# A two-block float32 network: the delta net's keys and queries in one stationary operand, and the first block's second layer on 512 tokens

**Profile.** The page is one execution under the profiler, slowest core; times in us unless marked ns, Lnnn a source line. Parts: engine busy times, 40 slices in busy tenths (PEclk is TensorE's granted clock), DMA queues, the critical chain, the costliest instruction groups (busy, mean ns, idle before and its releaser), DMA issues.

```text
span 2721.5 us, 47174 instructions
## 1 busy us (share of the span) xinstructions
PE 2570.0 (94%) x18455; PEld 2265.6 (83%) x18455; DVE 1164.2 (43%) x2143; ACT 978.7 (36%) x1744; POOL 1325.2 (49%) x790
## 2 busy tenths in 40 slices
PE   8979999999997999999899899999999989999999
PEld 7957999999994999999878688788766567788887
DVE  6874422124586432122567644201588812320210
ACT  4344422223445342222445422332456542321221
POOL 4762766567575276556744320132211155564562
PEclk9998999999998899999989989999999999999999
DMA  5210222322220122232313100221111142232322
GB/s 159 78 47 16 79 92 79 100 79 83 95 78 32 32 82 85 81 108 73 98 49 120 34 2 3 69 86 62 55 61 49 47 163 93 66 104 93 93 93 77
DMA packets 175676, 203.89 MB, mean 75 GB/s; under 512 B 6436, under 2 KB 160647, under 8 KB 175255
## 3 DMA queue, kind: packets, MB, share of 16 engines
q1 hardware_dynamic: 172176, 199.57, 22.7%
q10 hardware_dynamic: 3334, 2.06, 0.3%
HBM read 193.23 MB, written 8.39 MB: 74 GB/s over the span
## 4 chain that ended last, share of the span: by engine, by line
PE 75%; POOL 5%; DVE 5%; issue 5%; ACT 4%; POOLq 2%; DVEq 2%; DMA 1%; ACTq 1%; SPq 0%
PE ps L737 17%; PE ps L738 17%; PE ps L739 17%; PE ps L1610 7%; PE ps L988 4%; POOL wlo L2944 4%; POOLq L2989 2%; PE ps L1487 1%; ACT p_slc L2102 1%; PE ps L1432 1%; ACTq L2104 1%; ACT p_t L2159 1%; PE ps L1467 1%; POOL conv L2987 1%; PE ps L1211 1%
## 5 line engine op out<-in xcount | busy, mean ns | idle before, releaser
L2944 POOL TENSOR_TENSOR wlo<-wraw,whi 128x1024 fp32r<-128x1024 f32 x364 | 877.5, 2433 | 884.2 <-ACT whi L1694 884.0
L737 PE MATMUL ps<-hn_hi,whi 128*128 128x264 f32 (+1 forms) x2752 | 889.7, 323 | 22.8 <-POOL wlo L2944 9.8
L738 PE MATMUL ps<-hn_lo,whi 128*128 128x264 f32 (+1 forms) x2752 | 879.4, 320 | 0.0
L739 PE MATMUL ps<-hn_hi,wlo 128*128 128x264 f32 (+1 forms) x2752 | 877.8, 319 | 0.0
L737 PEld LDWEIGHTS ps<-hn_hi,whi 128*128 128x128 f32 x2752 | 523.4, 190 | 61.3 <-issue 19.3
L739 PEld LDWEIGHTS ps<-hn_hi,wlo 128*128 128x128 f32 x2752 | 522.6, 190 | 36.0
L738 PEld LDWEIGHTS ps<-hn_lo,whi 128*128 128x128 f32 x2752 | 523.4, 190 | 31.7
L1694 ACT CAST whi<-wraw 128x2048 fp32r<-128x2048 f32 x182 | 346.7, 1905 | 556.3 <-PE ps L739 380.8
L737 PE MATMUL ps<-ff_hi,whi 128*128 128x264 f32 x704 | 201.1, 286 | 4.1 <-POOL wlo L2944 4.1
L739 PE MATMUL ps<-ff_hi,wlo 128*128 128x264 f32 x704 | 200.4, 285 | 0.0
L738 PE MATMUL ps<-ff_lo,whi 128*128 128x264 f32 x704 | 200.0, 284 | 0.0
(11 more groups left out here) (486 smaller groups left out, 4226.6 us busy)
## 6 DMA issues: line engine op xcount, KB each, us to landing
wraw<-in_w_in SPq DMA_DIRECT2D x54, 1024.0 KB, 5.2
wraw<-in_w_gate_up SPq DMA_DIRECT2D x44, 1024.0 KB, 5.1
wraw<-in_w_up SPq DMA_DIRECT2D x16, 1024.0 KB, 5.5
wraw<-in_w_down SPq DMA_DIRECT2D x16, 1024.0 KB, 4.9
wraw<-in_w_out SPq DMA_DIRECT2D x12, 1024.0 KB, 5.0
wraw<-in_w_down SPq DMA_DIRECT2D x16, 768.0 KB, 4.6
wraw<-in_w_down SPq DMA_DIRECT2D x16, 640.0 KB, 4.3
gate_dram<-gate_out SPq DMA_DIRECT2D x16, 256.0 KB, 2.0
```

The costliest lines, as they stand in the source:

```text
L737: nc.tensor.matmul(dst, whi[:, slot, c:c + P], rhs_hi, start=start, stop=False)
L738: nc.tensor.matmul(dst, whi[:, slot, c:c + P], rhs_lo, start=False, stop=False)
L739: return nc.tensor.matmul(dst, wlo[:, slot, c:c + P], rhs_hi, start=False, stop=stop)
L2944: last = nc.gpsimd.tensor_tensor(wlo[:, slot, part], wraw[:, slot, part], whi[:, slot, part].bitcast(F32), ALU.subtract)
```

**Old kernel.**

| | before |
|---|---|
| time, median of 3 | 2720.17 us |
| the profiled execution's own time | 2723.61 us |
| its span | 2721.5 us |
| TensorE busy, matmuls | 2570.0 us (94%), 18455 |
| VectorE busy | 1164.2 us (43%) |
| ScalarE busy | 978.7 us (36%) |
| GpSimd busy | 1325.2 us (49%) |
| mean granted TensorE clock | 0.967 |

**Task.**

```python
for l in range(2):
    ...
    h = h + jnp.concatenate([attn_out, conv_out], axis=-1) @ w_out[l]
    hn = rmsnorm(h, norm2_g[l])
    gate, up = jnp.split(hn @ w_gate_up[l], 2, axis=-1)
    h = h + (jax.nn.silu(gate) * up) @ w_down[l]
h = rmsnorm(h, final_g)
return h[:, N_META:]
```

```python
def step(state, inp):
    qd, ke, u_c, w_c, qk_c, gl = inp
    v_new = u_c - jnp.einsum('bhcd,bhde->bhce', w_c, state)
    o = jnp.einsum('bhcd,bhde->bhce', qd, state) + jnp.einsum('bhij,bhje->bhie', qk_c, v_new)
    state = state * gl[..., None, None] + jnp.einsum('bhcd,bhce->bhde', ke, v_new)
    return state, o
```

**Modification.** The second layer's output projection works on the 512 real tokens in halves of 256, and its feed-forward on the same tokens in one fill of 512 columns (one bank) in place of two of 264; VectorE, ScalarE and GpSimd follow with pieces of that size. To tell the layers apart, the loop over the layers is unrolled on every engine. In the delta net a new tile `keys_queries` holds, for each head and chunk, 64 columns of keys and 64 of queries; one matmul with the state gives both products, the keys' in the half of the partitions where the `v_tok2` product is added, the queries' in the other half. GpSimd copies the queries there once a tile, piece banks alternate between 4 and 6, and `dw` and `dvn` move to another place, so that one wait of the DMA queue for `oa_done` goes.

```diff
-        dw_t = put("dw_t", [P, DN_HEADS, 2, CHUNK], wraw_at)
-        dvn = put("dvn", [P, DN_HEADS, P], wraw_at + 4096)
-        dw_last = put("dw_last", [P, DN_HEADS, 2, CHUNK], work + 16384)
-        dvn_last = put("dvn_last", [P, DN_HEADS, P], work + 16384 + 4096)
+        keys_queries = put("keys_queries", [P, DN_HEADS, 2, P], scratch)
+        dvn = put("dvn", [P, DN_HEADS, P], scratch + 8192)
...
+        def piece_bank(k):
+            return 4 + 2 * (k % 2)
...
+        HALVES = [(j, j // 2, HALF * (j % 2), HALF, 1) for j in range(4)]
+        WHOLES = [(2 * oc + 1, oc, N_META, SEQ, 2) for oc in range(2)]
+
+        def ff_parts(l):
+            return WHOLES if l == DEPTH - 1 else HALVES
+
+        def out_tokens(l, f):
+            n = SEQ // 2 if l == DEPTH - 1 else HALF
+            a = N_META + n * (f % 2) if l == DEPTH - 1 else n * (f % 2)
+            return slice(a, a + n), n
...
-            with sp.Fori(0, DEPTH) as l:
+            for l in range(DEPTH):
...
             for j in range(4):
-                if j == 2:
-                    sp.wait_ge(oa_done, 12)
                 if j == 3:
                     sp.wait_ge(sq_o_ready, 2)
...
-                        for j in range(4):
-                            oc, half = j // 2, j % 2
+                        for j, oc, a, w, count in parts:
...
                             for k in range(KD):
-                                last = product(ps[:, bank, 0:HALF], s, k, oc,
-                                               hn(hn_hi, k, HALF * half, HALF),
-                                               hn(hn_lo, k, HALF * half, HALF), k == 0, k == KD - 1)
-                            last.then_inc(products_done, 1)
+                                last = product(ps[:, bank, 0:w], s, k, oc, hn(hn_hi, k, a, w), hn(hn_lo, k, a, w),
+                                               k == 0, k == KD - 1)
+                            last.then_inc(products_done, count)
...
             def new_values(k, t, ch, g):
...
+                pe.wait_ge(queries_ready, t + 1)
                 pe.wait_ge(state_ready, max(2, k + 1))
-                if k:
-                    pe.wait_ge(vn_ready, k)
-                    pe.wait_ge(oi_ready, k)
+                if k >= 2:
+                    pe.wait_ge(oi_ready, k - 1)
                 for j in range(HG):
                     hh = HG * g + j
-                    nc.tensor.matmul(ps[r, 4, tile(j)], dx_t[t % 2][r, hh, :], v_tok2[r, t, hh, :],
+                    nc.tensor.matmul(ps[:, piece_bank(k), tile(j)], keys_queries[:, hh, ch, :], state[:, hh, :],
                                      start=(j == 0), stop=False, skip_group_check=True)
                 for j in range(HG):
                     hh = HG * g + j
-                    last = nc.tensor.matmul(ps[r, 4, tile(j)], dw_of(t)[:, hh, ch, :], state[:, hh, :],
+                    last = nc.tensor.matmul(ps[r, piece_bank(k), tile(j)], dx_t[t % 2][r, hh, :], v_tok2[r, t, hh, :],
                                             start=False, stop=True, skip_group_check=True)
                 last.then_inc(vn_done, 1)
-                for j in range(HG):
-                    hh = HG * g + j
-                    last = nc.tensor.matmul(ps[r, 6, tile(j)], qkv[:, hh, P * t + CHUNK * ch:P * t + CHUNK * (ch + 1)],
-                                            state[:, hh, :], start=True, stop=True)
-                last.then_inc(oi_done, 1)
...
                 for ch in range(2):
-                    last = nc.scalar.mul(dw_of(t)[:, :, ch, :], blocks_of(ch, 0, DN_HEADS), -1.0)
+                    last = nc.scalar.mul(keys_queries[:, :, ch, half_rows(ch)], blocks_of(ch, 0, DN_HEADS), -1.0)
                 last.then_inc(dw_ready, 1)
...
                         for j, oc, a, w, count in ff_parts(l):
                             pool.wait_ge(gate_act, l * GLUS + i * 4 + (8 + ff_at + j + 1))
-                            nc.gpsimd.tensor_tensor(glu_gate[:, j, :], glu_gate[:, j, :],
-                                                    rstd_rows[:, HALF * (j % 2):HALF * (j % 2 + 1)], ALU.mult
-                                                    ).then_inc(gate_rows, 1)
+                            g = glu_piece(glu_gate, l, j, oc, w)
+                            nc.gpsimd.tensor_tensor(g, g, rstd_rows[:, a:a + w], ALU.mult).then_inc(gate_rows, count)
...
+            def queries(t):
+
+                if t == 0:
+                    pool.wait_ge(x2_moved, 16)
+                    pool.wait_ge(silu_done, DN_HEADS + 2)
+                else:
+                    pool.wait_ge(vn_done, 4 * t)
+                for ch in range(2):
+                    own = slice(P * t + CHUNK * ch, P * t + CHUNK * (ch + 1))
+                    last = nc.gpsimd.tensor_copy(keys_queries[:, :, ch, half_rows(1 - ch)], qkv[:, 0:DN_HEADS, own])
+                last.then_inc(queries_ready, 1)
...
             for t in range(NT2):
                 first_inverse(t)
+                queries(t)
                 if t + 1 < NT2:
                     decay_parts(t + 1)
                 end_keys(t)
```

More of the change, by code:

```diff
@@ L448, in hybrid_blocks @@
         vn_done = sem("vn_done")
-        oi_done = sem("oi_done")
+        queries_ready = sem("queries_ready")
         vn_ready = sem("vn_ready")
@@ L782, in _, with glu_pair @@
             last.then_inc(lam_step, 1)
-            with pe.Fori(0, DEPTH) as l:
+            for l in range(DEPTH):
                 first = l * PANELS_L
-                def glu_pair(n, glu_at, hn_at, p=0, idx=None, adds=None):
+                def glu_pair(n, glu_at, hn_at, p=0, idx=None, adds=None, parts=HALVES):
                     for s in range(2):
@@ L794, in glu_pair @@
                                 pe.wait_ge(hn_ready, hn_at + (k + 1))
-                                for j in range(4):
-                                    a = HALF * (j % 2)
+                                for j, oc, a, w, count in parts:
                                     if k == 0 and adds is not None:
                                         pe.wait_ge(h_added, adds + j)
-                                    last = product(ps[:, j, 0:HALF], 0, k, j // 2, hn(hn_hi, k, a, HALF),
-                                                   hn(hn_lo, k, a, HALF), k == 0, k == KD - 1)
+                                    last = product(ps[:, j, 0:w], 0, k, oc, hn(hn_hi, k, a, w),
+                                                   hn(hn_lo, k, a, w), k == 0, k == KD - 1)
                                     if k == KD - 1:
-                                        last.then_inc(products_done, 1)
+                                        last.then_inc(products_done, count)
                                 if k == 5:
@@ L811, in glu_pair @@
                                 pe.wait_ge(gate_scaled, l * GLUS + (4 + j - 1))
-                            if idx is not None and s and j == 2:
+                            if idx is not None and s and j >= 2:
                                 pe.wait_ge(rms_ready, idx + 1)
@@ L970, in out_fill @@
                 def out_fill(f):
-                    half, j, oc = f % 2, f // 8, f // 2 % 4
+                    j, oc = f // 8, f // 2 % 4
+                    own, w = out_tokens(l, f)
                     if f % 8 == 0:
@@ L982, in out_fill @@
                         if k0:
-                            x_hi, x_lo = (hn(x, k0 + k, HALF * half, HALF) for x in (hn_hi, hn_lo))
+                            x_hi, x_lo = (hn(x, k0 + k, own.start, w) for x in (hn_hi, hn_lo))
                         else:
[L985 to L988, removed]
+                            x_hi, x_lo = (x[:, k, own] for x in (att_hi, att_lo))
+                        dst = ps[:, wo_bank(f), 0:w]
+                        for i, (wt, x) in enumerate(((whi, x_hi), (whi, x_lo), (wlo, x_hi))):
+                            last = nc.tensor.matmul(dst, wt[:, j % 2, c:c + P], x, start=(k == 0 and i == 0),
                                                     stop=(k == 3 and i == 2))
@@ L1066, in _ @@
                                 pe.wait_ge(w_split, first + at + bb * 4 + (2 * b + s + 3))
-                                for j in range(4):
-                                    oc, half = j // 2, j % 2
+                                for j, oc, a, w, count in ff_parts(l):
                                     if s == 0:
@@ L1073, in _ @@
                                         kf = s * n // 2 + k
[L1074 to L1077, removed]
+                                        last = product(ps[:, 4 * b + j, 0:w], s, k, oc, ff_hi[:, kf, a:a + w],
+                                                       ff_lo[:, kf, a:a + w], kf == 0, kf == n - 1)
+                                    if s == 1:
+                                        last.then_inc(products_done, count)
+                                    elif j == 3:
                                         last.then_inc(products_done, 1)
@@ L1261, in state_products @@
```

(72 more changed lines are left out.)

24 lines of the change are left out of this document (12 added, 12 removed).

**Outcome.** The edit saved 1.1% of the run time.

The changed kernel takes 2690.17 us (median of 4 executions, 2686.47 to 2694.1) against 2720.5 us for the kernel before in the same comparison (2718.91 to 2723.67): a ratio of 0.9893, 95% interval 0.9876 to 0.9909, or 30 us less. In a second comparison, beside its parts, the same kernel took 2698.16 us against 2722.76: 0.9908, interval 0.9887 to 0.9929, or 25 us less. The profiled execution after (span 2684.7 us, time 2686.47) is the shortest of the four.

A forecast was written before the change was run, and what follows sets the result against it. What the change acts on was taken as bound by TensorE, not its feeders. Feed-forward 18 us, output projection about 1 and delta net 10 sum to 29 us: 2691 us, between 2676 and 2708.

The forecast's parts named there:

- The feed-forward, forecast 18 us: Second layer's gate, up and down matmuls: 3168 of 264 columns become 1584 of 512, 384 us to 366.
- all on the path: Second layer's feed-forward: the whole 18 us of TensorE matmul time saved shortens the kernel.
- The output projection, forecast 1 us: Second layer: its 384 output matmuls lose 8 of 264 columns, about 1 us.
- The delta net, forecast 13 us net of which 10 were counted: Delta net: separate query product goes, 15.5 us; the wider key product gives back 2.6 us.
- bared waits: Delta net: shorter TensorE work between pieces exposes some waits for ScalarE and VectorE; 10 of 13 us counted.
- the discount: Delta net: 13 us net counted as 10, for exposed waits on ScalarE and VectorE.
- The unrolled layers, forecast nothing: Loop over the layers, unrolled on every engine: priced at nothing.
- The way to slower, 2740 us: GpSimd lags, TensorE waits 1 us at 38 panels; delta net waits 5 us in 4 tiles; slower 0.03.

The follow-up runs named there:

- its parts: Change taken apart, against the kernel before (2722.76 us): layers unrolled only 2714.01 us; unrolled with merged delta net 2712.79; unrolled with 512-column fills 2700.85.
- the one with separate products: Change with the delta net's separate query product put back, layers unrolled and 512-column fills kept: 2700.85 us, ratio 0.9919; with filler 2684.45 us, 0.9867.

**Why the prediction was right, and where only its sum was.**

The change made the kernel 25 to 30 us faster, in two comparisons (ratios 0.9893 and 0.9908); 2691 us was forecast and 2690.17 measured. The main cause is the second layer's feed-forward in fills of 512 columns: 15.3 us of it. Unrolling the loop over the layers, priced at nothing, gave 4 to 10 us. The delta net's stage is 4 to 10 us shorter in three profiles of the change's form than the mean of three with the old one, and in the medians of the kernels with and without it the part is 1 to 3 us. That the sum came so close is in part luck: the delta net gave less than forecast and the unrolling more. The mechanism was right where most of the gain is: TensorE sets the pace, and a matmul costs what its starts in a full stretch show.

**The feed-forward, forecast 18 us.** The cost per matmul was read from starts in a full window, 0.121 us for 264 columns and 0.231 for 512. It held: TensorE's busy time in the stage fell by 18.1 us, from 388.8 to 370.7. The step that failed is "all on the path": 2.8 us came back as idle time of TensorE (5.8 us against 3.0), with four waits for a weight panel's low half in place of two. The stage went from 391.8 us to 376.4 or 376.5 in every kernel that has fills of 512 columns, and with the delta net put back as it was, the kernel took 2700.85 us against 2714.01 with unrolling alone, 13 us apart. The Trainium skill, page "TensorE: Matmul & The Clock Gate", section "Wait — 56ns, not 53.3ns?", gives the start-to-start time of a warm matmul as its columns at 2.4 GHz and some 2.5 ns. By that, two of 264 columns would cost 225 ns and one of 512 would cost 216, an estimate of 9 ns a pair where this trace shows 11; the trace's own steps of 121 and 231 ns lie above it for these split float32 operands.

**The output projection, forecast 1 us.** Its second half of matmuls spans 22.4 us after against 23.1 before; twice that difference is 1.4.

**The delta net, forecast 13 us net of which 10 were counted, the rest lost to bared waits.** The work was sized well: the queries' product of 0.97 us left each of 16 pieces, the merged one takes 1.09 us where the keys' took 0.92, and one wait of 1.3 us went. That is 15.5 - 2.7 + 1.3 = 14.1 us, and with the clock at 1.00 in both kernels the stage measured 165.3 against 179.3 us, 14.0. The step that failed is the reason and size of the discount. No wait was bared: TensorE's other waits in the stage are the same before and after. The granted clock took about half of the gain: 0.90, 0.88 and 0.86 in three profiles of the merged product against 0.93, 0.93 and 0.91 with the separate ones, so the stage went from 191.7 us on average (190.3, 190.4, 194.3) to 185.0 (181.8, 185.4, 187.8). Around TensorE's two waits of 1.3 and 1.2 us in each tile the clock falls to its lower level, 1.2 of 2.4 GHz. In the same profiles it is there for 37, 44 and 51 us of the stage with the merged product, against 27, 27 and 34 with the separate ones. If every us at half the clock costs half a us, the 15 us more on average cost 7.3 (an estimate), and 14.0 less 7.3 is the 6.7 us that the stage gained. Three quarters of the 15 us lie in the last tile: 7, 7 and 14 us at the lower level with the separate products, 14, 24 and 24 with the merged one. That the clock is the cause, and not the waits themselves, was shown by filling those two waits with matmuls whose results nobody reads, which shortens neither: the clock stayed at 1.00, the changed kernel's ratio to the kernel before fell from 0.9908 to 0.9834 (2675.58 us) and that of the one with separate products from 0.9919 to 0.9867 (2684.45 us), some 20 and 14 us (16 for the change if its first comparison's 0.9893 is taken). The same page of the Trainium skill, section "What's actually happening", says that the gate follows how busy TensorE has recently been, and that activity releases it; the trace agrees, with 1.00 against 0.88 in the delta net for some 1.1 us of filler in each wait. Why the clock stays down for longer with the merged product wasn't tried; with three profiles of each form, and one of the old form also at 14 us in its last tile, chance has a share in how much.

**The unrolled layers, forecast nothing.** This step failed outright. With unrolling alone the kernel took 2714.01 us against 2722.76, ratio 0.9974 with an interval of 0.9963 to 0.9985. Where one layer follows the other, TensorE waited 1.7 us in the loop and then fell to the lower clock, and VectorE stood still for 3.29 us; unrolled, the same 49 matmuls span 5.7 us instead of 9.1. The other 4 us of the gain lie within its interval and were found in no stage that all profiles of unrolled code share.

**The way to slower, 2740 us,** had GpSimd fall behind with the coarser pieces and the delta net wait for the query copies. GpSimd did not fall behind: TensorE's idle time in the feed-forward grew by 2.8 us, not by 1 us at each of 38 panels. The query copies cost TensorE nothing: a tile's two take GpSimd 1.16 us, and in the middle tiles it then sits idle for 15.9 us before it scales the keys.

**What to carry to other kernels.**

Where an engine is full, read a matmul's cost from how many start in a window, and sum by that: it gave 18 us for 18.1. Where it pauses for a microsecond or so again and again, look at the granted clock of the stretch before and after a saving, since work that is taken out between pauses can come back as a lower clock; cheap matmuls in the pause settle what is at stake, and here they are worth more (16 to 20 us) than the saving itself (14). A loop of two passes over a long body can have a price at its seam, here 3.4 us; look there for idle time that nothing in the profile explains, and for a lower clock behind it.

**What the runs showed of the hardware.**

Around two waits of TensorE of 1.3 and 1.2 us, with 2 us of work between them, the granted clock fell to half in each of the four tiles: for 7 us in each in the kernel before, and in three profiles of the merged product for 7 to 10 us in the first three tiles and 14 in the last (in one of them from within the key products that start at 1675.05 us to 1689.5). In two of these three it fell again in the last tile, for 10 us, behind no wait longer than 0.3 us; why isn't known. Four identity matmuls in each of the two waits removed all of this. At the lower clock a matmul of 264 columns started every 0.22 us, at the full one every 0.12.

The same kernel's stretch behind the delta net, which the change doesn't touch, took 440.0 us in one profile and 446.6 in another, and the kernel with unrolled layers and the merged delta net spread from 2705.14 to 2720.79 us. So a difference of some 7 us between single profiles of this kernel can be the clock alone.
